# Second feed-forward layer: the down projection by seven block products

**Profiler page.** How to read it: one execution, slowest core, us unless ns; L and a number is a source line. 1 busy time by engine, 2 the same in 40 slices (tenths; PEclk the granted TensorE clock), 3 DMA queues, 4 the chain that set the end, 5 groups by cost and what they waited for, 6 DMA issues and landing times. The chain is left out here.

```text
span 2795.4 us, 40167 instructions
## 1 busy us (share of the span) xinstructions
PE 2716.6 (97%) x13996; PEld 2265.4 (81%) x13996; DVE 1748.1 (63%) x2463; ACT 1317.1 (47%) x2035; POOL 1391.5 (50%) x1065
## 2 busy tenths in 40 slices
PE   8999999999999999999999999999898999999998
PEld 7788888887778888888877888887786888888886
DVE  6677777772764454555577777778428554455554
ACT  5577777772444444411245555555425444443112
POOL 1355555553687777644322222221247777775444
PEclk9999999999999999999999999999899999999998
DMA  3000000004122122522020000000321222125221
GB/s 140 25 10 10 8 8 8 18 1 160 52 91 87 70 90 90 204 91 101 34 115 29 33 31 31 31 23 24 158 106 38 91 90 85 72 104 197 92 89 60
DMA packets 54391, 195.34 MB, mean 70 GB/s; under 512 B 6544, under 2 KB 9872, under 8 KB 53776
## 3 DMA queue, kind: packets, MB, share of 16 engines
q1 hardware_dynamic: 54288, 193.95, 18.6%
HBM read 148.84 MB, written 45.09 MB: 69 GB/s over the span
## 5 line engine op out<-in xcount | busy, mean ns | idle before, releaser
L1332 PE MATMUL ffn_ps<-ffn_b,weights_hi 128*128 128x512 f32 x704 | 275.3, 391 | 9.3 <-DVE ffn_conv L1267 2.9
L1334 PE MATMUL ffn_ps<-ffn_b,weights_lo 128*128 128x512 f32 x704 | 274.2, 389 | 0.0
L1333 PE MATMUL ffn_ps<-ffn_b,weights_hi 128*128 128x512 f32 x704 | 274.2, 389 | 0.0
L1208 POOL TENSOR_TENSOR ffn_y_lo<-ffn_y_raw,ffn_y_hi 128x1024 fp32r<-128x1024 f32 x44 | 107.1, 2457 | 236.0 <-ACT ffn_y_hi L1129 236.0
L799 POOL TENSOR_TENSOR up_local_lo<-up_sums,up_local_hi 128x512 fp32r<-128x512 f32 x126 | 170.2, 1353 | 105.1 <-ACT up_local_hi L794 105.1
L409 POOL TENSOR_TENSOR weights_lo<-weights_raw,weights_hi 128x1024 fp32r<-128x1024 f32 (+2 forms) x64 | 124.5, 1949 | 191.3 <-ACT weights_hi L404 191.3
L2549 ACT ACTIVATE dif_p<-dif_s,dif_neg_max 128x1024 f32<-128x1024 f32 x128 | 143.1, 1118 | 140.3 <-DVE dif_neg_max L2754 140.3
L1332 PE MATMUL ffn_ps<-ffn_b,up_local_hi 128*128 128x512 f32 x504 | 197.8, 392 | 7.3 <-POOL up_local_lo L799 6.3
L1333 PE MATMUL ffn_ps<-ffn_b,up_local_hi 128*128 128x512 f32 x504 | 197.3, 391 | 0.0
L1334 PE MATMUL ffn_ps<-ffn_b,up_local_lo 128*128 128x512 f32 x504 | 197.2, 391 | 0.0
L1129 ACT ACTIVATE ffn_y_hi<-ffn_y_raw 128x1024 fp32r<-128x1024 f32 x44 | 44.2, 1053 | 314.8 <-PE ffn_ps L1334 314.6
(11 more groups left out here) (420 smaller groups left out, 8170.7 us busy)
## 6 DMA issues: line engine op xcount, KB each, us to landing
weights_raw<-in_up SPq DMA_DIRECT2D x44, 512.0 KB, 3.3
up_raw<-in_up SPq DMA_DIRECT2D x44, 512.0 KB, 3.9
ffn_products<-ffn_conv SPq DMA_DIRECT2D x44, 512.0 KB, 2.6
ffn_y_raw<-ffn_products SPq DMA_DIRECT2D x44, 512.0 KB, 4.1
ffn_down_raw<-in_down SPq DMA_DIRECT2D x24, 512.0 KB, 6.6
weights_raw<-in_diff_qkv SPq DMA_DIRECT2D x23, 512.0 KB, 3.2
weights_raw<-in_down SPq DMA_DIRECT2D x20, 512.0 KB, 6.2
x_spill<-x_in SPq DMA_DIRECT2D x16, 512.0 KB, 3.7
```

Of the source, the lines that this page charges most:

```text
L1332: pe.matmul(out, hi, x_hi, start=start, stop=False, skip_group_check=True)
L1333: pe.matmul(out, hi, x_lo, start=False, stop=False, skip_group_check=True)
L1334: return pe.matmul(out, lo, x_hi, start=False, stop=stop, skip_group_check=True)
```

**Timings so far.**

- time, median of 3 runs: 2798.08 us (2795.98 to 2798.77)
- profiled execution: 2797.17 us, span 2795.4 us
- TensorE busy: 2716.6 us, 97% of the span
- VectorE, ScalarE, GpSimd busy: 1748.1 us (63%), 1317.1 us (47%), 1391.5 us (50%)
- granted TensorE clock, mean: 0.989
- HBM read and written: 148.84 MB and 45.09 MB, 69 GB/s over the span

**Task.**

```python
def conv_ffn(h, w_up, conv_w, conv_b, w_down):
    u = h @ w_up
    pad = CONV_WIDTH // 2
    u = lax.conv_general_dilated(
        u, conv_w[:, None, :].astype(u.dtype), window_strides=(1,), padding=((pad, pad),),
        dimension_numbers=('NWC', 'WIO', 'NWC'), feature_group_count=2 * D_FF) + conv_b
    g, val = jnp.split(u, 2, axis=-1)
    return (jax.nn.silu(g) * val) @ w_down
...
    for i in range(DEPTH):
...
        x = x + conv_ffn(rmsnorm(x, ffn_norm_g[i]), ffn_w_up[i], ffn_conv_w[i], ffn_conv_b[i],
                         ffn_w_down[i])
    return rmsnorm(x, final_norm_g)
```

**Modification.** The second layer's down projection becomes a Winograd form of Strassen's product on blocks: output features and positions are halved, and contraction tiles are taken in six steps, five of which have two tiles in each half and one of which has one. Each step has seven block products with four outputs (q) each. Three of the seven go on accumulating in the bank of an earlier product of the step, so that sums which several results share are never formed by another engine; VectorE adds each bank to one or two quarters of the residual. The sums of the products' tiles are made by GpSimd in place. The weight blocks and their sums are made and split during the first layer's down projection, unit by unit (20 units of 14 blocks of 128x128, two in each of ten groups), and kept in HBM; the second layer loads them, a product's at a time, into a ring of four. The short step's weights are made within the second layer. The residual is loaded in two halves, and the squares of the final norm are summed by quarters. The diff, cut to its core:

```diff
+STEPS = ((0, 2), (4, 2), (8, 2), (12, 1), (14, 2), (18, 2))
+SHORT = 3
+ORDER = ("P1", "P2", "P3", "P6", "P5", "P7", "P4")
...
+def sum_blocks(dve, buf, summed, count):
+    def block(at):
+        return buf[:, at:at + 2, :]
+    for i, (to, a, b, op) in enumerate(((8, 0, 4, ALU.subtract), (4, 4, 6, ALU.add), (10, 4, 0, ALU.subtract),
+                                        (12, 2, 10, ALU.subtract))):
+        need(dve, summed, count + i if i else 0)
+        dve.tensor_tensor(block(to), block(a), block(b), op).then_inc(summed, 1)
...
+class Prepare:
...
+    def load(self, sp, i, j):
+        need(sp, self.stored[j], 32 * i)
+        step, q = (2 * i + j) // 4, (2 * i + j) % 4
+        first = STEPS[step + (step >= SHORT)][0]
+        for r in range(2):
+            sp.dma_start(self.raw[j][:, 4 * r:4 * r + 4, :],
+                         self.source[first:first + 4, :, 2 * q + r, :].rearrange("a p m -> p a m")) \
+              .then_inc(self.loaded[j], 16)
+    def store(self, sp, i, j):
+        sp.wait_ge(self.lo_done[j], i + 1)
+        for z, part in enumerate((self.high[j], self.low[j])):
+            sp.dma_start(self.dest[2 * i + j, z], flat(part).bitcast(F32)).then_inc(self.stored[j], 16)
...
+    def sums(self, dve, i, j):
+        dve.wait_ge(self.loaded[j], 32 * i + 32)
+        sum_blocks(dve, self.raw[j], self.summed[j], 4 * i)
...
+        TARGETS = {"P1": ("11",), "P2": ("11",), "P3": ("12",), "P6": ("21",), "P5": ("12", "22"), "P7": ("22",), "P4": ("21",)}
...
+        BANKS_AFTER = {0: -3, 1: -1, 2: 1, 3: 0, 4: 3, 5: 2, 6: 5}
+        GOES_ON = (3, 4, 6)
...
+        LOWS = ((0,), (T1, T1), (1,), (2,), (T2, T2), (3,), (4,), (T3, T3), (5,), (T4, T4), (6,))
...
+            def load_tiles(s):
+                first, size = STEPS[s]
+                for j in range(2 * size):
+                    sp.wait_ge(y_stored, 16 * (first + j + 1))
+                    sp.dma_start(tiles[s % 2][:, j, :], y_dram[first + j]).then_inc(tiles_loaded[s % 2], 16)
+            def load_weights(n):
+                slot, at, first = ring(n) % W_RING, P * WEIGHT_AT[ORDER[n % 7]], 4 * (n // 7 - (n // 7 > SHORT))
+                for z in range(2):
+                    sp.dma_start(weights[slot][z].rearrange("p (u e) m -> p u (e m)", e=2).bitcast(F32),
+                                 prepared[first:first + 4, z, :, at:at + 2 * P].rearrange("u p c -> p u c")) \
+                      .then_inc(weights_loaded[slot], 16)
+            def load_short():
+                for u in range(2):
+                    for r in range(2):
+                        for a in range(2):
+                            k, to = 4 * u + r, 4 * r + 2 * a
+                            sp.dma_start(short_raw[:, u, to:to + 2, :], down_dram[STEPS[SHORT][0] + a, :, k:k + 3:2, :]) \
+                              .then_inc(short_loaded, 16)
+            def load_x(odd):
+                for k in range(odd, KT, 2):
+                    sp.dma_start(x_out(k), x_dram[:, k, :]).then_inc(x_back[k], 16)
...
-                    load_y(0, 0)
-                    load_down(0, 0)
+                    if prepared is None:
+                        load_y(0, 0)
+                        load_down(0, 0)
+                    else:
+                        load_tiles(0)
+                        load_weights(0)
+                        load_x(0)
...
+            if prepared is not None:
+                store_y(PAIRS - 1)
+                sp.wait_ge(prod, product_no(PAIRS - 1, "P4"))
+                load_weights(3)
+                load_x(1)
+                load_tiles(1)
+                load_short()
+                full = [n for n in range(PHASES) if n // 7 != SHORT]
+                for n in full[W_RING:]:
+                    sp.wait_ge(acc_ready, 4 * full[ring(n) - W_RING] + 4)
+                    if n in TILES_WITH:
+                        s = TILES_WITH[n]
+                        sp.wait_ge(y_lo_done, 7 * s - 7)
+                        load_tiles(s)
+                    load_weights(n)
+                return
...
+            fetch(2, 0)
+            for i in range(prepare.pairs):
+                if i + 3 < GROUPS:
+                    fetch(i + 3, (i + 3) % 2)
+                for j in range(2):
+                    prepare.store(sp, i, j)
+                    if i + 1 < prepare.pairs:
+                        prepare.load(sp, i + 1, j)
+            ahead.load(sp, last_use)
+            for j in range(2):
+                prepare.wait_stored(sp, j)
...
+                for j in range(2):
+                    prepare.split_high(act, g - 1, j)
...
+                for s in range(len(STEPS)):
+                    for i, what in enumerate(LOWS):
+                        if s == 0 and i == 0:
+                            continue
+                        if len(what) == 2:
+                            difference(pool, s, what[0])
+                        else:
+                            block_lo(pool, 7 * s + what[0])
...
+                    if not end and m in (1, 4):
+                        prepare.sums(dve, g, m // 4)
+                    if m == 7 and not end:
+                        prepare.split_low(dve, g, 1)
...
+            for n in range(PHASES):
+                s, name = n // 7, ORDER[n % 7]
+                for q in range(4):
+                    dve.wait_ge(acc_ready, 4 * n + q + 1)
+                    for to in TARGETS[name]:
+                        if s == 0:
+                            dve.wait_ge(x_back[2 * q + (to[0] == "2")], 16)
+                        need(dve, acc_added, added_before(n, to, q))
+                        dve.tensor_tensor(target(to, q), target(to, q), out_bank(n, q), ALU.add).then_inc(acc_added, 1)
+                if s == 1 and name in ("P2", "P7"):
+                    u = int(name == "P7")
+                    dve.wait_ge(short_loaded, 16 * 8)
+                    sum_blocks(dve, short_raw[:, u], short_summed, 4 * u)
+                if s == 2 and name in ("P2", "P7"):
+                    u = int(name == "P7")
+                    dve.wait_ge(short_hi_done, u + 1)
+                    dve.tensor_tensor(short_lo[:, u], short_raw[:, u], short_hi[:, u].bitcast(F32), ALU.subtract) \
+                       .then_inc(short_lo_done, 1)
...
+            for n in range(PHASES):
+                s, (hi, lo) = n // 7, parts_of(n)
+                size = STEPS[s][1]
+                if s == SHORT:
+                    pe.wait_ge(short_lo_done, 2)
+                else:
+                    pe.wait_ge(weights_loaded[ring(n) % W_RING], 32 * (ring(n) // W_RING + 1))
+                pe.wait_ge(y_hi_done, n + 1)
+                pe.wait_ge(y_lo_done, n + 1)
+                def w_part(z, q, k):
+                    if s == SHORT:
+                        return (short_hi, short_lo)[z][:, q // 2, WEIGHT_AT[ORDER[n % 7]] + q % 2, :]
+                    return weights[ring(n) % W_RING][z][:, 2 * q + k, :]
+                i = n % 7
+                old = n - i + BANKS_AFTER[i]
+                for q in range(4):
+                    o = 4 * n + q
+                    if o == 1:
+                        fourth(PAIRS - 1)
+                    if o in (2, 3, 4, 6):
+                        pe.wait_ge(*{2: (u2_done, PAIRS - 1), 3: (v_done, PAIRS - 1),
+                                     4: (conv_done[0], PAIRS), 6: (conv_done[1], PAIRS)}[o])
+                    need(pe, acc_added, added(old, q) if old >= 0 else 0)
+                    for k in range(size):
+                        mm = passes(out_bank(n, q), w_part(0, q, k), w_part(1, q, k), hi[:, k, :], lo[:, k, :],
+                                    k == 0 and i not in GOES_ON, k == size - 1)
+                    mm.then_inc(acc_ready, 1)
...
```

More of the change, by code:

```diff
@@ L63 @@
 HX_AT = 28928
+WEIGHTS_AT = HX_AT - 512 - 24 * KB
 HX_HI_AT, HX_LO_AT = HX_AT, HX_AT + 56 * KB
@@ new lines, with __init__, at, sem @@
+class Prepare:
+    def __init__(self, nc, source, dest):
+        def at(name, dt, offset):
+            return [nc.alloc_sbuf_tensor_at(f"prepare_{name}{j}", [P, UNIT, P], dt, offset=offset + 8 * KB * j) for j in range(2)]
+        def sem(name):
+            return nc.alloc_semaphore(name=f"prepare_{name}")
+        self.source, self.dest, self.pairs = source, dest, FULL_UNITS // 2
+        raw_at, hi_at = HX_AT + 8 * KB * HIGH_AT[B11], HX_AT + 8 * KB * LOW_AT[B11]
+        self.raw, self.low, self.high = at("raw", F32, raw_at), at("low", F32R, raw_at), at("high", F32R, hi_at)
+        self.loaded, self.stored, self.summed, self.hi_done, self.lo_done = [
+            [sem(f"{n}{j}") for j in range(2)] for n in ("loaded", "stored", "summed", "high", "low")]
+    def load(self, sp, i, j):
[10 more added lines that the diff above has]
+            sp.dma_start(self.dest[2 * i + j, z], flat(part).bitcast(F32)).then_inc(self.stored[j], 16)
+    def wait_stored(self, eng, j):
+        eng.wait_ge(self.stored[j], 32 * self.pairs)
+    def sums(self, dve, i, j):
```

(185 more changed lines are left out.)

49 lines of the change are left out of this document (30 added, 19 removed).

**Forecast.** TensorE was taken to set the pace, with the transfers in doubt. 29 us saved, less 2 (short step), 8 (stall) and 3 (first layer), gave 16 us: 2782 us, range 2768 to 2801.

**After the run.** Run time stayed within half a per cent, up by 0.43%.

The kernel after takes 2807.89 us (median of 5 runs, 2806.92 to 2810.81); the kernel before took 2795.98 us beside it. The ratio is 1.0043, 95% interval 1.0028 to 1.0057: slower by 12 us, where 16 us less were forecast. The profiled spans, 2806.1 and 2795.4 us, differ by 10.7 us.

| stretch | before | after | difference |
|---|---|---|---|
| start to the first matmul of the second attention | 1403.3 us | 1428.1 us | +24.8 |
| from there to the first matmul of the second down projection | 1128.0 us | 1130.2 us | +2.2 |
| second down projection | 242.1 us | 225.0 us | -17.1 |
| from its end to the end | 22.1 us | 22.8 us | +0.7 |

The account below looks back on a forecast made before the run.

Parts of the forecast that it names:

- the first layer's term: First layer's down projection: preparation moves 6.7 MB in each group of 21 us; with 8 banks of slack, 3 us lost.
- The second layer's terms: Second layer's down projection: 29 us gained by fewer matmuls, less 2 us for the short step and 8 us for a stall.
- 29 us for 132 matmuls fewer: Second down projection: 924 matmuls instead of 1056, at 0.222 us each, save 29.3 us if TensorE stays fed.
- 8 for a stall: Start of second down projection: about 7.5 MB up to the fifth product's weights take 21 us, about 8 us too late.
- 2 for the short step: Second down projection's short step: 22 us of VectorE adds against 18.7 us of matmuls, 3.3 us too many, 2 taken off.
- The way to a slower kernel that I had named: Small pieces bring transfers to some 200 GB/s; full steps take 45 us, first layer's groups wait; near 2825 us; slower 0.16.

**Why the prediction was wrong.**

The main cause: the preparation of the second layer's weight blocks, put into the first layer's down projection, costs 25 us there, and the second layer gains back only 17. Before, the attention behind the first layer began at 1403.3 us, with the change at 1428.1 us. With 18 of the 20 units not prepared it began at 1406.6 us, and the kernel took 2781.4 us instead of 2807.9.

*The step that failed is the first layer's term.* I had counted bytes (6.7 MB in each group), set them against the slack of eight PSUM banks, and taken off 3 us for the layer. It measured 24.8. (The 6.7 MB are what the whole group moves: two units of 0.5 MB loaded and 1.8 MB stored, about 4.7 MB, are the preparation's, and 2.1 MB the group's own loads.) Three things were wrong in it:

- Slack is not a rate. Eight banks cover a delay once. Here VectorE falls behind in every group, so once the banks are used up its period becomes that of TensorE: 23.5 us a group instead of 21.8.
- I had not followed the order of SyncE's queue. A unit's raw weights share their buffer with the low part, and so are loaded only when the last store of that buffer has landed in HBM. Two such round trips, with 2 MB of loads in front of one, make a loop of 23 us; VectorE stood 56.1 us before unloaded units, and the adds that its program has behind those sums stood with it.
- I had put no price on VectorE's new work beside GpSimd's. Of the 80 sums (128x256, both inputs in SBUF) 67 take 424 to 427 ns, but the 13 that had an operation of GpSimd beside them take up to 2.65 us and raise the average to 599; a unit's low part takes 3.55 us beside GpSimd instead of 2.02.

Each of the two limits holds the groups by itself, which is why either one taken away alone did little. With the raw weights loaded ahead of the stores a group still took 23.0 us, because more of the sums (28 of 80) then ran against operations of GpSimd: they averaged 1187 ns, and VectorE was busy for 178 of 180 us. With the loads left behind the stores and GpSimd's low parts replaced by copies on ScalarE a sum took 454 ns, but VectorE waited 79.0 us for loads and a group took 24.1 us. With both at once the groups ran at TensorE's pace and the kernel took 2789.8 us. A rival, that there are simply too many bytes, fell with that run: the same transfers moved at 297 GB/s instead of 281. The attention behind the stage still began 5.2 us later there than before the change, at 1408.5 us.

That GpSimd is what slows VectorE's sums is shown by taking its operations away, and again within one trace: in the kernel after, no sum without an operation of GpSimd beside it took over 427 ns, and each of the others took more. What the two engines share is not shown by these times alone. The Trainium skill says, in "SBUF — State Buffer", section "Who interferes with whom", that a tensor_tensor of VectorE with both inputs in SBUF contends with GpSimd's reads, while an instruction with at most one SBUF input, outside the modes that use two ports, does not. The trace agrees: the adds, with one input in PSUM, took 0.68 to 0.69 us in every run, and in the kernel after 0.68 us beside an operation of GpSimd or not. GpSimd's low parts of the products, before and after from 1165 to 1400 us, grew from 2.46 to 3.27 us on average, while those of the weights stayed at 2.40:

```profile
L1208 POOL TENSOR_TENSOR ffn_y_lo<-ffn_y_raw,ffn_y_hi 128x1024 fp32r<-128x1024 f32 x20 | 48.8, 2462 | 115.2 <-ACT ffn_y_hi L1129 115.2
...
L1476 POOL TENSOR_TENSOR ffn_y_lo<-ffn_y_raw,ffn_y_hi 128x1024 fp32r<-128x1024 f32 x20 | 64.8, 3266 | 50.6 <-ACT ffn_y_hi L1377 50.6
```

By the start of the stage's last group 17 of the 25 us are lost (1396.0 us instead of 1378.9). The rest lies at the end of the stage. The last store of a unit stands in the queue ahead of the attention's first weights. ScalarE waits 5.6 us for them, VectorE's last low parts wait for ScalarE, and TensorE stands 9.1 us before the attention, where it had stood 2.5. With those weights issued ahead of the last stores it stood 4.8 us.

*The second layer's terms were right, but for one of 1.9 us that they lacked.* The forecast was 29 us for 132 matmuls fewer, less 8 for a stall and 2 for the short step: 19. The stage shrank by 17.1 us, and its losses are 8.5 us of waiting for weights, 1.2 us of waiting for adds, and about 1.9 us in which nine matmuls behind the long wait ran 0.43 us apart instead of 0.227 (a granted clock of 0.50, the lower of the two levels, 1.2 GHz, after TensorE had stood 8.5 us): together 28.7. At the 0.2267 us at which the matmuls followed one another, the 132 are 29.9 us; 1.2 us stay unexplained. The stall before the fifth product was forecast at 8 us, because about 7.5 MB stood in front of its weights and would take 21 us. It measured 8.5, and from the issue of the first of these transfers to TensorE's start it was 22.7 us, so the way of reckoning held as well as the number. The short step, forecast at 2 us, cost 0.9.

*The way to a slower kernel that I had named did not happen.* Transfers in pieces of 512 bytes and 1 KB were to come down to 200 GB/s; in the 20 us around the stall they moved 391. The kernel became slower by a way that the forecast had not priced.

**What to carry to other kernels.**

Work that is moved under another stage is free only if every engine it uses has room in each period of that stage: add up the period of each engine, with its operations priced as they run beside the others and in-order waits included, and follow the loop of each reused buffer (load, work, store, landing, load again) through the issuing queue. Buffers between engines hide a delay once, not a rate. When two limits lie close together, take both away in one run before concluding that either does not matter.

**What was not expected of the hardware.**

- The same VectorE sum of 128x256 values from SBUF took 425 ns, or up to 2.75 us when an operation of GpSimd ran beside it. The average depended on how many met one: 599 ns (13 of 80) while loads kept the sums back, 1187 ns (28 of 80) when they did not. Removing 50 us of waits thus lengthened the work behind them by 47 us.
- The second layer reads its weight blocks from HBM in rows of 1 KB, and the price was small: its busiest 20 us, in which rows of 512 bytes, 1 KB and 4 KB mix, moved 391 GB/s with the DMA engines busy throughout (share 1.07). The busiest 20 us of the kernel before, at the start of the first layer's down projection (1160 to 1180 us), moved 416 GB/s at a share of 1.03. No run changes the length of the rows alone.
